# Neighbourhood attention: softmax on unscaled scores in PSUM, 18 dense products a step, branch products one pair later

**Profiler page.** One profiled execution on the slowest core, in us unless ns is written; L12 is line 12 of the kernel. 1 busy time (PEld: TensorE's weight loads), 2 busy tenths in 40 slices (PEclk: granted clock), 3 DMA queues, 4 the chain that ended last, 5 costly groups with the idle time before them and its releaser, 6 DMA issues.

```text
span 2681.9 us, 34531 instructions
## 1 busy us (share of the span) xinstructions
PE 2557.1 (95%) x11928; PEld 2059.3 (77%) x11928; DVE 1156.6 (43%) x1582; ACT 580.5 (22%) x996; POOL 1798.2 (67%) x816
## 2 busy tenths in 40 slices
PE   7989999999999898999999999989999999899999
PEld 5867777688887686777768888768877777688887
DVE  3654434544455465434354445554226753311100
ACT  2132311311100213331221110032313431211100
POOL 5756677588887475667758888725432447588887
PEclk9989999999999899999999999989988999999999
DMA  3212222223354121222213235501112212232233
GB/s 126 87 63 82 79 89 86 71 94 101 110 204 172 57 87 63 86 78 87 93 65 100 96 109 205 196 31 56 48 55 65 77 56 94 65 100 94 96 113 104
DMA packets 70212, 250.83 MB, mean 94 GB/s; under 512 B 8305, under 2 KB 8433, under 8 KB 70001
## 3 DMA queue, kind: packets, MB, share of 16 engines
q1 hardware_dynamic: 66816, 241.74, 27.0%
q10 hardware_dynamic: 3312, 7.95, 0.9%
HBM read 247.56 MB, written 2.10 MB: 93 GB/s over the span
## 4 chain that ended last, share of the span: by engine, by line
PE 69%; issue 11%; POOL 9%; DMA 7%; DVE 3%; ACT 1%; SPq 0%; POOLq 0%; DVEq 0%; ACTq 0%
PE bank L462 16%; PE bank L458 16%; PE bank L459 16%; DMA w_raw<-weights 6%; POOL w_lo L384 5%; POOL w_hi L381 4%; PE bank L412 3%; PE bank L414 3%; PE bank L413 3%; PE bank L685 1%; PE bank L418 1%; PE bank L419 1%; PE bank L420 1%; PE bank L484 1%; PE bank L710 1%
## 5 line engine op out<-in xcount | busy, mean ns | idle before, releaser
L381 POOL TENSOR_TENSOR w_hi<-w_raw,one 128x1024 fp32r<-128x1024 f32 x405 | 778.2, 1922 | 843.0 <-PE bank L462 501.6
L384 POOL TENSOR_TENSOR w_lo<-w_raw,w_hi 128x1024 fp32r<-128x1024 f32 x405 | 1021.5, 2522 | 31.8
L458 PE MATMUL bank<-act_hi,w_hi 128*128 128x512 f32 x1840 | 732.6, 398 | 21.0 <-DVE acc L1781 9.5
L459 PE MATMUL bank<-act_lo,w_hi 128*128 128x512 f32 x1840 | 721.4, 392 | 0.0
L462 PE MATMUL bank<-act_hi,w_lo 128*128 128x512 f32 x1904 | 470.4, 389 | 0.0
L458 PEld LDWEIGHTS bank<-act_hi,w_hi 128*128 128x128 f32 x1840 | 348.7, 190 | 107.0 <-issue 17.9
L462 PEld LDWEIGHTS bank<-act_hi,w_lo 128*128 128x128 f32 x1904 | 357.4, 188 | 74.4
L459 PEld LDWEIGHTS bank<-act_lo,w_hi 128*128 128x128 f32 x1840 | 348.6, 189 | 75.5 <-issue 3.8
L458 PE MATMUL bank<-f_hi,w_hi 128*128 128x512 f32 x528 | 206.8, 392 | 0.0
L459 PE MATMUL bank<-f_lo,w_hi 128*128 128x512 f32 x528 | 206.6, 391 | 0.0
L462 PE MATMUL bank<-f_hi,w_lo 128*128 128x512 f32 x528 | 132.5, 391 | 0.0
(11 more groups left out here) (388 smaller groups left out, 3514.9 us busy)
## 6 DMA issues: line engine op xcount, KB each, us to landing
w_raw<-weights SPq DMA_DIRECT2D x405, 512.0 KB, 3.4
mod_raw<-mods SPq DMA_DIRECT2D x48, 512.0 KB, 4.2
bias<-bias ACTq DMA_DIRECT2D x8, 512.0 KB, 4.4
resid<-x SPq DMA_DIRECT2D x8, 256.0 KB, 5.2
out<-resid ACTq DMA_DIRECT2D x8, 256.0 KB, 4.2
params<-params ACTq DMA_DIRECT2D x2, 534.5 KB, 3.6
ctx_raw<-ctx SPq DMA_DIRECT2D x1, 1024.0 KB, 4.7
second<-second SPq DMA_DIRECT2D x1, 972.5 KB, 6.7
```

What stands on the lines that cost most here:

```text
L381: nc.gpsimd.tensor_tensor(w_hi[:, j, :], w_raw[:, j, :], one[:, 0:1].to_broadcast([P, 1024]), ALU.mult)\
L384: nc.gpsimd.tensor_tensor(w_lo[:, j, :], w_raw[:, j, :], w_hi[:, j, :].bitcast(F32), ALU.subtract).then_inc(blocks_split, 1)
L458: mm(out, w_hi[:, slot, tile * P:tile * P + P], rows_hi, start=start, stop=False)
L459: mm(out, w_hi[:, slot, tile * P:tile * P + P], rows_lo, start=False, stop=False)
```

**Timings so far.**

| | before |
|---|---|
| median of 3 runs | 2681.16 us (2674.22 to 2688.09) |
| the profiled execution | 2683.64 us, span 2681.9 us |
| TensorE / VectorE / ScalarE / GpSimd busy | 95% / 43% / 22% / 67% |
| TensorE busy, 2050 to 2060 us | 6.07 of 10 us, granted clock 0.66 |
| TensorE busy, 2110 to 2120 us | 7.42 of 10 us, granted clock 1.00 |
| TensorE busy, 2140 to 2150 us | 7.36 of 10 us, granted clock 0.94 |
| first dense matmul of the attention stage | 2037.0 us |
| first dense matmul after it (`merging`) | 2184.9 us |

**Task.**

```python
def neighborhood_attention(q, k, v, k_ctx, v_ctx, rpb):
    ...
    scale = NA_HEAD_DIM ** -0.5
    s_loc = jnp.einsum('brqhd,brkhd->bhrqk', qg, kb).astype(jnp.float32) * scale + bias
    s_loc = jnp.where(mask, s_loc, NEG_INF_2)
    s_ctx = jnp.einsum('brqhd,bkhd->bhrqk', qg, k_ctx).astype(jnp.float32) * scale
    p = jax.nn.softmax(jnp.concatenate([s_loc, s_ctx], axis=-1), axis=-1).astype(v.dtype)
    ...
def merge_branches(o_na, o_gla, og, m_a, m_b, gla_norm_g, w_br_na, w_br_gla, w_o):
    o_gla = rmsnorm_2(o_gla, gla_norm_g)
    o_gla = o_gla.reshape(*o_gla.shape[:2], -1).astype(og.dtype) * jax.nn.silu(og)
    y = jax.nn.sigmoid(m_a) * (o_na @ w_br_na) + jax.nn.sigmoid(m_b) * (o_gla @ w_br_gla)
    return y @ w_o
```

**Modification.**

- VectorE adds the bias, multiplied by the inverse of the query's scale (`q_unscale`), to the local half of the scores in PSUM, and takes the row maximum from PSUM. The pass that scaled the context half is gone. ScalarE's exp reads PSUM and takes the scale as an operand.
- The dense matmuls of pairs 1 to 3 are dealt out as 18 in each step. The gate blocks stay with their pair; the branch block comes in the pair after, the last one behind the steps. The blocks of weights are stored in that order.
- The multiplication of the gla output by its gate comes before the norm, and the norm's gain goes into the copy out of PSUM. The spreading of the norm (`gla_spread`, four matmul groups that now all use bank 2), the products with it and the high and low parts are done one head in each of steps 0 to 4.
- The first two bias rows are loaded ahead of the square root of the gla norm, and `tmp` holds two sets of gates. One group of sums (`query_sums(3)`) goes ahead of an output-gate block.

The diff, cut to its core:

```diff
+NA_GATE = (0, 2, 5, 8)
+NA_BRANCH = (4, 7, 10, 11)
+NA_GATE_USE, NA_BRANCH_USE = (0, 1, 3, 5), (2, 4, 6, 7)
...
+            def na_gate(p, j, first, last):
+
+                b = B2_NA + NA_GATE[p] + j
+                slot, out = b % 2, bank[j][:, :]
+                if first == 0:
+                    free(j, use_2("na", j, NA_GATE_USE[p] if j == 0 else p, 0))
+                    pe.wait_ge(hi_split, b + 1)
+                for r in range(first, last):
+                    part_, k = divmod(r, KT)
+                    w = slice(k * P, k * P + P)
+                    if part_ < 2:
+                        mm(out, w_hi[:, slot, w], (act_hi if part_ == 0 else act_lo)[:, k, :], start=(r == 0),
+                           stop=False)
+                    else:
+                        if r == 2 * KT:
+                            take(b)
+                        ins = low_part(out, slot, k, act_hi[:, k, :], k == KT - 1)
+                        if k == KT - 1:
+                            ins.then_inc(blocks_done, 1)
...
+            def na_branch(p, j, ks):
+
+                b = B2_NA + NA_BRANCH[p]
+                to = 0 if j else 2
+                if ks[0] == 0:
+                    take(b)
+                    pe.wait_ge(y_lo_ready, 4)
+                    free(to, use_2("na", to, NA_BRANCH_USE[p] if j else p, 0))
+                for k in ks:
+                    ins = product(bank[to][:, :], b % 2, 4 * j + k, y_hi[:, k, :], y_lo[:, k, :], k == 0, k == 3)
+                if ks[-1] == 3:
+                    ins.then_inc(na_half if j == (1 if p == 3 else 0) else blocks_done, 1)
...
+            na_gate(0, 0, 0, 9)
+            gla_sums(1)
+            na_scores(1)
+            na_gate(0, 0, 9, 24)
+            pe.wait_ge(o_spread, 1)
+            gla_spread(0)
+            na_turn(0)
+
+            na_gate(0, 1, 0, 6)
+            na_values(0)
+            na_scores(2)
+            na_gate(0, 1, 6, 12)
+            gla_spread(1)
+            na_turn(1)
...
+            for p in range(1, 4):
+                n = 4 * p
+                na_gate(p, 0, 0, 9)
+                na_values(n - 1)
+                na_scores(n + 1)
+                na_gate(p, 0, 9, 18)
                 na_turn(n)
+
+                na_gate(p, 0, 18, 24)
+                na_gate(p, 1, 0, 3)
+                na_values(n)
+                na_scores(n + 2)
+                na_gate(p, 1, 3, 12)
+                na_turn(n + 1)
+
+                na_gate(p, 1, 12, 21)
+                na_values(n + 1)
+                na_scores(n + 3)
+                na_gate(p, 1, 21, 24)
+                na_branch(p - 1, 0, (0, 1))
+                na_turn(n + 2)
+
+                na_branch(p - 1, 0, (2, 3))
+                na_branch(p - 1, 1, (0,))
+                na_values(n + 2)
+                if p < 3:
+                    na_scores(n + 4)
+                na_branch(p - 1, 1, (1, 2, 3))
+                na_turn(n + 3)
+            na_branch(3, 1, (0, 1, 2, 3))
             na_values(15)
+            na_branch(3, 0, (0, 1, 2, 3))
...
+            for h in range(2):
+                bias_rows_in(h)
+            act.wait_ge(y_t, 4)
+            for h in range(2, 4):
+                bias_rows_in(h)
             act.wait_ge(o_squares, 2)
             out_of("oss", root_o[:, :], ACT.Sqrt, cols=16, bias=eps, scale=1.0 / P)
...
                     act.wait_ge(na_negmax, 2 * n + s + 1)
-                    run(na_prob[:, n % 2, s, :], na_prob[:, n % 2, s, :], ACT.Exp, bias=negmax[:, j:j + 1],
+                    run(na_prob[:, n % 2, s, :], bank[4 + 2 * (n % 2) + s][:, :], ACT.Exp, bias=negmax[:, j:j + 1],
+                        scale=q_scale[:, 2 * (n // 4) + s, n % 4:n % 4 + 1],
                         accum_out=rowsum[:, j:j + 1]).then_inc(na_prob_ready, 1)
...
+            def na_gates(p):
+
+                if p >= 2:
+                    act.wait_ge(bank_free[2], use_2("na", 2, p - 2, 0) + 2)
+                    act.wait_ge(bank_free[0], use_2("na", 0, NA_BRANCH_USE[p - 2], 0) + 2)
+                for j in range(2):
+                    act.wait_ge(blocks_done, B2_NA + NA_GATE[p] + j + 1)
+                    run(tmp[:, 2 * (p % 2) + j, :], bank[j][:, :], ACT.Sigmoid).then_inc(bank_free[j], 1)
...
+                na_exp(n)
+                if 1 <= n <= 4:
+                    y_high(n - 1)
...
+                if b == (3 if p == 0 else 2):
+                    na_gates(p)
...
+            for h in range(2):
+                read_out(dve, f"og{h}")
+                read_out(dve, f"o{h}")
+                v.tensor_tensor(o_gla[:, h, :], o_gla[:, h, :], og[:, h, :], ALU.mult).then_inc(y_t, 1)
             read_out(dve, "qss")
+            for m in range(4):
+                v.tensor_scalar(q_unscale[:, 2 * m:2 * m + 2, :].rearrange("p s t -> p t s"),
+                                root_q[:, 8 * m:8 * m + 8].rearrange("p (t s) -> p t s", s=2), 8.0, None, ALU.mult)
...
             def gla_normed(h):
                 ready(dve, f"ob{h}")
-                v.scalar_tensor_tensor(o_gla[:, h, :], o_gla[:, h, :], sec(S_GLA), bank[BANK_OF[f"ob{h}"]][:, :],
-                                       ALU.mult, ALU.mult).then_inc(bank_free[BANK_OF[f"ob{h}"]], 1)
-                read_out(dve, f"ob{h}")
-                read_out(dve, f"og{h}")
-                v.tensor_tensor(o_gla[:, h, :], o_gla[:, h, :], og[:, h, :], ALU.mult).then_inc(y_t, 1)
+                v.tensor_tensor(o_gla[:, h, :], o_gla[:, h, :], bank[BANK_OF[f"ob{h}"]][:, :], ALU.mult)\
+                    .then_inc(bank_free[BANK_OF[f"ob{h}"]], 1)
+
+            def gla_low(h):
+                dve.wait_ge(y_hi_ready, h + 1)
+                v.tensor_tensor(y_lo[:, h, :], o_gla[:, h, :], y_hi[:, h, :].bitcast(F32), ALU.subtract)\
+                    .then_inc(y_lo_ready, 1)
...
-                    j, row, scores = 2 * (n % 2) + s, na_prob[:, n % 2, s, :], bank[4 + 2 * (n % 2) + s]
-                    slot, scale = 2 * (p % 2) + s, q_scale[:, 2 * p + s, b:b + 1]
+                    j, scores = 2 * (n % 2) + s, bank[4 + 2 * (n % 2) + s]
+                    slot = 2 * (p % 2) + s
+                    scale, unscale = (t[:, 2 * p + s, b:b + 1] for t in (q_scale, q_unscale))
                     dve.wait_ge(na_scored, 2 * n + s + 1)
-                    if n >= 2:
-                        dve.wait_ge(na_turned, 2 * (n - 2) + s + 1)
                     if b == 0:
                         dve.wait_ge(bias_loaded[slot], 16 * (p // 2) + 16)
-                    v.scalar_tensor_tensor(row[:, 0:256], scores[:, 0:256], scale, bias[:, slot, b, :],
-                                           ALU.mult, ALU.add)
-                    did(v.tensor_scalar(row[:, 256:512], scores[:, 256:512], scale, None, ALU.mult))
-                    did(v.tensor_reduce(mx[:, j:j + 1], row, AXX, ALU.max))
-                    v.tensor_scalar(negmax[:, j:j + 1], mx[:, j:j + 1], -1.0, None, ALU.mult).then_inc(na_negmax, 1)
+                    did(v.scalar_tensor_tensor(scores[:, 0:256], bias[:, slot, b, :], unscale, scores[:, 0:256],
+                                               ALU.mult, ALU.add))
+                    did(v.tensor_reduce(mx[:, j:j + 1], scores[:, :], AXX, ALU.max))
+                    v.tensor_scalar(negmax[:, j:j + 1], mx[:, j:j + 1], scale, -1.0, ALU.mult, ALU.mult)\
+                        .then_inc(na_negmax, 1)
...
+            na_rows(0)
+            read_out(dve, "oss")
+            did(v.reciprocal(rroot_o[:, :], root_o[:, :]))
             gla_roots(0)
-            na_rows(0)
-            gla_normed(0)
-            gla_normed(1)
             gla_roots(1)
             na_norm(0)
-            na_rows(1)
-            gla_normed(2)
-            gla_normed(3)
-            na_norm(1)
-            for h in range(4):
-                dve.wait_ge(y_hi_ready, h + 1)
-                v.tensor_tensor(y_lo[:, h, :], o_gla[:, h, :], y_hi[:, h, :].bitcast(F32), ALU.subtract)\
-                    .then_inc(y_lo_ready, 1)
-            dve.wait_ge(y_lo_ready, 4)
-            for n in range(2, 16):
+            for n in range(1, 16):
                 p, b = divmod(n, 4)
                 na_rows(n)
+                if n <= 4:
+                    gla_normed(n - 1)
+                if b == 3 and p > 0:
+                    na_gated(p - 1, 0, False)
                 na_norm(n)
+                if n <= 4:
+                    gla_low(n - 1)
                 if b == 0:
                     na_low(p - 1)
-                if b == 3:
-                    na_gated(p)
+                if b == 3 and p > 0:
+                    na_gated(p - 1, 1, True)
+            na_gated(3, 1, False)
+            na_gated(3, 0, True)
...
-        out += [gb[m:m + 2], tiles([tile_of(a["w_branch_gla_2"][0], k, m + j) for j in range(2) for k in range(4)])]
+    br = [tiles([tile_of(a["w_branch_gla_2"][0], k, m + j) for j in range(2) for k in range(4)])
+          for m in range(0, KT, 2)]
```

(76 more changed lines are left out.)

2 lines of the change are left out of this document (1 added, 1 removed).

**Predicted.** The prediction took TensorE to bound the kernel, except in the attention stage, where it waits for the softmax on VectorE and ScalarE. Savings of 7.7 and 8.6 us less 3.9 us gave 12.4 us: 2669 us, range 2658 to 2680.

**After the run.** Change in run time: -1.2%.

| | before | after |
|---|---|---|
| median | 2683.92 us (2674.22 to 2688.09, 4 runs) | 2649.10 us (2647.30 to 2655.01, 4 runs) |
| ratio after / before | | 0.9879, 95% interval 0.9847 to 0.9912 |
| span of the profiled execution | 2681.9 us | 2647.8 us |
| first product of `in_tiles(0)`, whose outputs VectorE masks | 1975.2 us | 1976.6 us |
| first dense matmul of the attention stage | 2037.0 us | 2025.0 us |

The kernel became 34.8 us faster. In the profiled executions it is 35.1 us ahead at the end of the attention stage (2184.84 - 2149.72) and 34.1 us at the end of the span, so the rest of the program gives 1.0 us back. Of the 35.1 us the stage itself brings 23.1 us (147.8 against 124.7 us), and 12.0 us were there when the stage began, although before `in_tiles(0)` the changed kernel was 1.4 us behind.

A forecast was written before the change was run, and what follows sets the result against it.

The forecast's parts named there:

- The first pair of heads: Attention stage, first pair: bias about 5 us earlier, no branch wait for gla norm, VectorE at some 8.5 us a step; 8.6 us saved.
- The last three pairs: Attention stage, last three pairs with the extra gla work of step 4: 91.5 us and not 99.2, 7.7 us saved.
- the extra 2.4 us for the gla work of step 4: Attention stage, step 4: extra gla work of 2.4 us, counted within the 91.5 us of the last three pairs.
- the 1.5 us a pair for slow divisions: Each later pair: some 1.5 us left for divisions and the exp behind the sigmoids, within 29.7 us a pair.
- The late branch products: End of the attention stage: the last branch block's 24 matmuls stand behind the steps, losing 3.9 us.
- The shorter pass on VectorE: Softmax in the attention stage: the removed pass gives VectorE 0.95 us a step.
- The case for slower: Attention stage: divisions about 2 us throughout, some 9 us a step, three pairs over 105 us, kernel 2687 us; slower 0.06.

**Why the prediction was wrong.**

The prediction gave 2669 us, 12.4 us saved, with a range from 2658 to 2680; measured were 2649.1 us, 34.8 us saved. The direction was right, the time lies outside the range.

The main cause of the measured time is one kind of thing in three places: moving work past a wait took away TensorE's idle time there, and with it much of the time at the lower clock. From the building of the gla tiles (`in_tiles(0)`) to the end of the attention stage TensorE has the same 1293 matmuls in both kernels; its idle time there fell from 23.4 to 1.2 us, and its busy time from 186.2 to 171.9 us, as more of the matmuls ran at the higher of the two clock levels. What was missed, in order:

**The step that failed: everything was looked for inside the attention stage.** The prediction had no term for the group of sums (`query_sums(3)`) that the change puts ahead of an output-gate block, some 50 us before the stage, and of the edits tried alone or taken back alone that one line is the largest: alone in the kernel before it brought 14.2 us by the medians (2667.69 against 2681.89 us, ratio 0.9951, interval 0.9934 to 0.9968). VectorE's masking of the gla products overwrites the squares that these sums read. While the sums stood behind 24 dense matmuls, the masking waited for these too, TensorE then stood still for 6.51 us, and the granted clock was 0.50 in the 15 us behind it, so that the gla output products took 12.3 us and not 6.7. With the line moved, the masking runs beside the dense block, and these products run at a clock of 1.00. The stall was to be seen in the profile before: the list of TensorE's waits has 6.5 us for that tile. The line of the diff was read and no price was put on it. Without the 13.4 us that the stretch up to the stage gained, the time would by subtraction have been near 2662 us, inside the range.

**The first pair of heads, forecast to save 8.6 us, saved 15.5** (46.1 to 30.6 us). The forecast had the bias arriving 5 us earlier, branch products that don't wait for the gla norm, and then VectorE setting the pace at 8.5 us a step. The first part held: the first exp starts 6.6 us after the stage and not 11.6. The second named the wrong wait: what TensorE waited for before was not the branch products' input but VectorE's copy ahead of the spreading of the norm, 5.3 us. The third didn't happen: TensorE was busy in 29.4 of the 30.6 us. The 15.5 us are 6.7 us of idle time, 5.4 us of branch products (24 matmuls at 0.226 us) that now stand at the end of the stage and come back there, and some 3.4 us of clock. Two moves act on the same wait. With the norm of the gla output finished in two steps again the first pair took 36.8 us, since TensorE again stood 3.28 us for a copy on VectorE; with the bias loads issued late again it took 37.4 us, and the kernel 2660.71 us. In each of these two kernels the pair had 4.1 us more idle time than in the full change, and 2.1 and 2.7 us more busy time at a lower clock, which the estimate left out.

**The last three pairs, forecast to save 7.7 us, saved 12.0** (99.2 to 87.2 us). That 18 dense matmuls in each step would take the wait away was right: with them dealt out as 24, 12, 24 and 12 again, and all else changed, the kernel took 2659.97 us, 11 to 12 more, and a pair over 32 us. A pair was forecast at 29.7 and took 29.3, 29.5 and 28.4 us. The error is in the extra 2.4 us for the gla work of step 4 and in the 1.5 us a pair for slow divisions: TensorE's matmuls covered both, and it had no idle time in these pairs. Of the 12.0 us, 8.4 were idle time and 3.6 clock.

**The late branch products, forecast to cost 3.9 us, cost 4.3**: from the last transposes to the first dense matmul behind the stage there were 2.6 us and are now 6.9. The 24 matmuls are 5.4 us of work there, and the idle time and low clock that stood in their place were 1.1 us. This held.

**The shorter pass on VectorE, named as 0.95 us a step, bought nothing.** With the scaled softmax put back alone in the changed kernel it took 2648.06 us (ratio 0.9880, against 0.9879 for the full change). Alone in the kernel before, the new softmax left a pair at 34 us and TensorE's idle time in the stage at 16.9 us, and the kernel was slower, ratio 1.0033 (1.0019 to 1.0046). The prediction gave the pass no term in its sum, but named it as part of why the pairs would shrink; it isn't. The wait at the end of a pair goes from the transposes through their copy, a table load, the exp and two divisions, and the removed pass of the next block stands beside that chain, as VectorE waits for the exp anyway: 3.03 us in front of one such division before, and 3.87 us in the same place with the new softmax alone.

**The case for slower**, divisions of 2 us throughout that would set 9 us a step, didn't come: half of the 32 divisions took 487 ns or less, and all of them together 31.3 us against 40.9 before. Its 2687 us doesn't follow from its own terms either: twelve steps of 9 us are 108 us, 8.8 over 99.2, and with 3.9 us for the late branch block and 8.6 us saved in the first pair that is 2685 us.

The parts make up the whole: 13.4 us between the gla tiles and the stage, 15.5 in the first pair, 12.0 in the others, 4.3 given back, are 36.6; less 1.4 us that the profiled execution was behind when that stretch began, 35.2, the lead of 35.1 us at the end of the stage but for rounding. None of it is less work on TensorE. What stays open is why the new softmax alone cost time: its profiled execution has no more idle time on TensorE than the kernel before, but slower matmuls, most of them in layers that the edit doesn't touch. Open too is the scatter of the clock between executions: just ahead of the stage the second group of gla output products ran at 0.50 in the full change and at 1.00 in the kernel with the scaled softmax, and the stage began 3.4 us apart.

**What to carry to other kernels.**

Price every hunk of a diff against the profile's list of TensorE's waits, above all a one-line change of order: a short operation that frees a buffer, put behind a long block, makes everyone who wants the buffer wait for the block. Where TensorE fills the time of a softmax with dense matmuls, give each step the same number, at least as many as the longest chain of one step needs, and count what a gap costs twice, once as idle time and once as the lower clock that can follow it (here 22.3 and 14.2 us). Work saved on an engine that only waits beside TensorE is worth nothing; look for the instruction that ends the wait before making anything shorter.

**What the runs showed of the hardware.**

- A division of 512 columns on VectorE took 0.49 us, or 1.9 to 2.4 us where GpSimd was splitting a block at the time: the one of 2.42 us began 0.31 us behind a splitting of 2.45 us and ended 0.28 us behind it (2066.70 and 2066.39 us). An addition of two tiles took 2.67 us beside such an instruction and 0.69 us alone. How often this happens depends on where in a step GpSimd is released: with the matmuls dealt out evenly the 32 divisions took 31.3 us, with the uneven deal put back 39.6 us. The Trainium skill, in "SBUF — State Buffer", section "SBUF: two separate sides", calls the pair of ports that VectorE and GpSimd share an exclusive lock, and says that of a GpSimd instruction and a VectorE instruction in a two-port mode or with two inputs in SBUF, the one that comes second is blocked for the whole of the first. The trace agrees: the slow division ends only behind GpSimd's instruction, which began ahead of it.
- The granted clock fell to 0.50 within an idle time of 6.5 us and stayed there for the 15 us that followed, although TensorE was busy in all of them, with some 90 matmuls of 64 to 128 columns. Idle time isn't needed for it: in the kernel after, the clock was 0.50 from 2013.4 to 2027.1 us, in the second group of gla output products and a few matmuls behind them, with no gap ahead, and with the scaled softmax put back the same products ran at 1.00. In the attention stage before, waits of 1.8 and 0.5 us close together were followed by eight dense matmuls in 2.1 to 3.5 us, where 1.8 us is the time at full clock.
- A table load on ScalarE took 1.28 us wherever exp followed a sigmoid, and the exp began right behind it (2075.26 and 2076.56 us). The Trainium skill, in "ScalarE: Activation LUTs", section "What ACT_TABLE_LOAD costs", has 1283 ns for the load itself, and the trace agrees. The page adds about 1380 ns of drain to each switch; here none is to be seen, as the copy before the load ended at 2075.25 us and the whole switch took 1.3 us.
- Exp took 0.78 us from PSUM with the scale as an operand and 0.72 us from SBUF without (medians of 32), a maximum over 512 columns 0.69 us from either.
